# When the rows of the third and fourth expert pair are gathered: split over two up stages, or all in the second pair's

## The chip, the cores and the metric

The kernel runs on one core of a Trainium2 chip. The metric is the device time of one execution in microseconds (us), lower is better. The core has a matrix engine (TensorE, PE in the profile; its weight loads are PEld), VectorE (DVE), ScalarE (ACT), GpSimd (POOL) and a sync engine (SP), which issues most of the DMA transfers here. Matrix products are written to PSUM, which has eight banks per partition; the other engines copy from there to SBUF, the working memory.

## What is computed

One inference step of a decoder layer: 256 prompt tokens and 32 sample tokens of width 1024 pass a recurrent mixer, a layer norm, and then a mixture of experts in which every token is sent to 4 of 32 experts. Almost all of the time goes into the experts:

```python
gate = xb @ wg[e] + bg[e]
up = xb @ wu[e] + bu[e]
gate = jnp.minimum(gate, SWIGLU_LIMIT)
up = jnp.clip(up, -SWIGLU_LIMIT, SWIGLU_LIMIT)
glu = gate * jax.nn.sigmoid(gate * SWIGLU_ALPHA)
return ((up + 1.0) * glu) @ wd[e] + bd[e]
```

Here xb are the rows of the tokens that were sent to expert e. The result is multiplied by the token's gate weight, summed over the token's experts, and followed by a gated input embedding and a last layer norm. Each of the three matrices of an expert is 1024 x 1024 in float32, 4 MiB.

## The kernel before

The first 240 us or so hold the input norm, the projections, the recurrent mixer and the router. After that the experts run in 16 pairs, p = 0 to 15. A pair has three stages: gate, up and down. Each stage is a product of eight steps over the contraction (`products`, k = 0 to 7), for two experts side by side in the array and two halves of the output. After each step a function `after_k` may put other work into PE's stream: `beside_gate`, `beside_up`, `beside_down`.

The weights stream from memory through six places of 2 MiB. SP issues the loads in the order of their use; ahead of each it waits until PE has used up what lay in that place (`part_free`: either the semaphore for the first half of a stage or the one for the end of a stage). PE waits for the landing of the two loads of each half stage before steps 0 and 4.

A pair needs its tokens' rows transposed, as the left operand. They are picked by a product with a one-hot matrix: `gather` issues, for one slice k of the width, six matmuls with the three bf16 parts of two token tiles and a seventh for the sample tokens. For pairs 2 and later this is done for four experts, so two pairs, at a time: `later_rows(p, n)` gathers one slice, 256 columns wide, into bank 6 or 7 (a unit, below), and ScalarE's `copy_rows` copies it to SBUF. Eight units make the rows for two pairs; the up stage of an even pair does units 0 to 3, that of the odd pair after it units 4 to 7. In each of these stages unit 0 stands after step 5 and the other three after step 7. A unit waits for the one-hot matrix (`OH_ok`), and for its bank: the first two for VectorE's sums of the pair before, which use the same banks (`cb_added`), later ones for the copy two units back (`xTe_ok`).

After the up stage VectorE forms the hidden activations (`up_half`, lines 2267 and 2271, out y_s) in two halves, PE transposes them (`h_transposes`, line 1283), ScalarE copies the transposes (`copy_h`), and the down stage begins. Beside the next pair's gate stage `combine_split` (line 1216) spreads the outputs over the tokens in banks 6 and 7, and VectorE adds them (`add_shares`, line 2239). ScalarE goes, per pair, through: splitting the outputs of the pair before, the sigmoid, four row copies, `copy_h`, the gate weights. VectorE makes the one-hots of the next four experts (`one_hot`) after all units of the present four are gathered, in the odd pair.

Of the kernel before, what the change touches and what calls it, by code (L numbers as in the profile page):

```python
# [18 lines left out]
KT = D // P  # L19
# [98 lines left out]
def trunk_step(nc, a, o):  # L118
# [16 lines left out]
    with ExitStack() as ctx:  # L135
# [545 lines left out]
        def _(pe):  # L681
# [491 lines left out]
            def gather(k0, nk, bank, c0, w):  # L1173


                for k in range(k0, k0 + nk):
                    out, cols_k = ps[:, bank, (k - k0) * w:(k - k0 + 1) * w], slice(k * P, (k + 1) * P)
                    for i in range(2):
                        for q in range(3):
                            mm(out, xb[:, i, q, cols_k], OH[:, i, c0:c0 + w], start=i == 0 and q == 0, stop=False)  # L1180
                    last = mm(out, xb_s[:, cols_k], OH[0:3 * NS, 2, c0:c0 + w], start=False, stop=True)
                last.then_inc(S["rows_mm"], 1)
# [106 lines left out]
            def beside_gate(p, k):  # L1289


                if p == 0:
                    if k in (1, 3):
                        if k == 1:
                            pe.wait_ge(S["OH_ok"], 1)
                            pe.wait_ge(S["st_ok"], 2)
                        gather(2 * (k - 1), 4, 4 + k // 2, 128, 128)
                    if k == 3:
                        pe.wait_ge(S["xTe_ok"], 2)
                    if k == 5:  # L1300
                        pe.wait_ge(S["GW_ok"], 1)
                        gates_to_rows(6)
                    if k == 6:
                        pe.wait_ge(S["GW_ok"], 2)
                        gates_to_rows(7)
                elif p == LAST:
                    if k == 1:
                        for half in range(2):
                            h_transposes(LAST - 1, half, 4 + half)
                elif 2 <= k <= 6:  # L1310
                    n = k - 2
                    if n == 0:
                        pe.wait_ge(S["z_by_dve"], 2 * p)
                        pe.wait_ge(S["OT_ok"], p)
                    if n < 2:
                        pe.wait_ge(S["xTe_ok"], 4 + 4 * min(p, GATHERS))
                        if p == BIAS_PAIR + 1:
                            pe.wait_ge(S["bias_added"], 5)
                        if p >= PLE_PAIR0:
                            pe.wait_ge(S["xr_ok"], min(p - PLE_PAIR0 + 1, KT))  # L1320
                        if p > PLE_PAIR0:
                            pe.wait_ge(S["ple_added"], 5 * (min(p - PLE_PAIR0, KT) + (p > PLE_LAST)))
                        if p == 1:
                            pe.wait_ge(S["GT_ok"], 2)
                            pe.wait_ge(S["OT_ok"], 2)
                    else:
                        pe.wait_ge(S["cb_added"], 5 * (p - 1) + n - 1)
                    combine_split(n, OT[(p - 1) % 3])

            def later_rows(p, n):  # L1330

                g = p // 2 + 1
                pe.wait_ge(S["OH_ok"], g + 1)
                if n < 2:
                    pe.wait_ge(S["cb_added"], 5 * p)
                    if p == 0:
                        pe.wait_ge(S["GT_ok"], 2)
                        pe.wait_ge(S["OT_ok"], 2)
                else:
                    pe.wait_ge(S["xTe_ok"], 4 + 4 * p + n - 1)  # L1340
                gather(4 * (p % 2) + n, 1, 6 + n % 2, 0, 256)

            def beside_up(p, k):


                if p == BIAS_PAIR and k == 2:
                    all_gates()
                if p < GATHERS and k == 5:
                    if p == BIAS_PAIR:
                        pe.wait_ge(S["pT_ok"], 2)  # L1350
                    later_rows(p, 0)
                if p < GATHERS and k == KT - 1:
                    for n in range(1, 4):
                        later_rows(p, n)
                if p == PLE_LAST and 1 <= k <= 5:
                    ple_product(KT, k - 1)
                if p == LAST and k == KT - 1:
                    pe.wait_ge(S["x_whole"], 3)
                    x_to_bank(2)
                    x_to_bank(3)  # L1360
# [82 lines left out]
        def _(act):  # L1443
# [253 lines left out]
            for p in range(NPAIR):  # L1697
# [15 lines left out]
                if p == BIAS_PAIR:  # L1713
                    act.wait_ge(S["pt_mm"], 2)
                    f(gates_T[:, :], ps[0:NE, 6, 0:NT], ACT.Copy).then_inc(S["pT_ok"], 1)
                for n in range(4):
                    if p < GATHERS:
                        k = 4 * (p % 2) + n
                        if p == 0 and n == 0:
                            act.wait_ge(S["st_out"], 16 * 7)  # L1720
                        copy_rows(4 + 4 * p + n, rows_x((p // 2 + 1) % 2, k).unsqueeze(1), ps[:, 6 + n % 2, 0:256])
                copy_h(p, *((hTe_last, 0) if p == LAST else (hTe, 4 if p == LAST - 1 else 0)))
                if p < GATHERS:
                    copy_gates(p + 2, 2)
# [733 lines left out]
```

## Time and profile before

| | us |
|---|---|
| median of 3 runs | 1198.09 |
| lowest and highest | 1197.76, 1199.85 |
| span of the profiled execution | 1199.7 |
| PE busy | 1128.7 |
| VectorE busy | 401.0 |
| ScalarE busy | 208.3 |
| moved by DMA | 442.20 MB, mean 369 GB/s |

The profile is of one execution. The page gives busy times, a strip of 40 slices of the span, and the chain of work that ended last: followed back from the last instruction, each step to what released it. Other views used here: windows give the busy time of each engine, the granted clock of PE (1.00 is 2.4 GHz) and the DMA rate in chosen stretches; the timeline lists instructions in order of time, with the idle time before each and what ended it; a line's view gives for its DMA issues the time from issue to landing. All times are from the start of the span.

### The profile page before, as it was taken

Reading aid. Unit: us, or ns where it says so; the run is one execution under the profiler, and the core shown is the slowest. Engines: PE = TensorE matmul, PEld = TensorE weight load, DVE = VectorE, ACT = ScalarE, POOL = GpSimd, SP = SyncE. Lnnn points to the kernel's source line nnn. Section 1 sums busy time; section 2 is a strip of 40 time slices with the busy share of each in tenths; the row PEclk is TensorE's granted clock in tenths of the full one; section 3 lists DMA queues with packets and bytes.
Section 4 is the critical chain, followed back from the end, with each engine's and each line's share of the span. In section 5 each row is a group of like instructions: output and inputs, shape, how many; then the busy total and the mean of one; then the engine's idle time right before and its main releaser. Section 6 shows DMA issues by size and latency. Waiting matters only on the chain.

```text
span 1199.7 us, 13344 instructions
## 1 busy us (share of the span) xinstructions
PE 1128.7 (94%) x5741; PEld 476.1 (40%) x5756; DVE 401.0 (33%) x626; ACT 208.3 (17%) x390; POOL 57.2 (5%) x69
## 2 busy tenths in 40 slices
PE   6899999999999999999999999999999999999996
PEld 5677775644333332333333333333333333232331
DVE  6976445642222123222222222222222322212213
ACT  4345332511010110010101010101010101020011
POOL 2200241200000000000000000000000000000000
PEclk9999999999999999999999999999999999999998
DMA  9652227699999999999999999999999999999994
GB/s 318 209 178 70 71 75 249 273 361 414 428 429 428 428 429 428 428 428 429 413 430 428 429 426 430 427 429 426 428 423 430 421 430 426 428 428 428 411 423 155
DMA packets 44636, 442.20 MB, mean 369 GB/s; under 512 B 5104, under 2 KB 5536, under 8 KB 18464
## 3 DMA queue, kind: packets, MB, share of 16 engines
q1 hardware_dynamic: 39712, 425.67, 85.0%
q0 software_dynamic: 4864, 15.64, 4.1%
q8 instruction: 48, 0.79, 0.3%
q14 instruction: 12, 0.10, 0.0%
HBM read 436.56 MB, written 4.73 MB: 368 GB/s over the span
## 4 chain that ended last, share of the span: by engine, by line
PE 62%; DMA 26%; DVE 7%; issue 1%; ACT 1%; SPq 1%; POOL 1%; DVEq 0%
PE ps L1240 39%; DMA four<-in_w_up 20%; PE ps L734 6%; DMA four<-in_w_gate 5%; PE ps L1125 3%; PE ps L1007 2%; DVE y_s L2271 2%; PE ps L1180 1%; PE ps L1216 1%; PE ps L762 1%; PE ps L1283 1%; DVE h_s L2267 1%; DMA V<-in_p_sample 1%; PE ps L1129 1%; PE ps L1234 1%
## 5 line engine op out<-in xcount | busy, mean ns | idle before, releaser
L1240 PE MATMUL ps<-ring,hTe 128*64 128x512 f32 x688 | 207.0, 599 | 5.1 <-issue 5.1
L1240 PE MATMUL ps<-four,xTe 128*64 128x512 f32 x608 | 181.4, 611 | 10.2 <-DMA four<-in_w_up 10.2
L1240 PE MATMUL ps<-ring,xTe 128*64 128x512 f32 x400 | 128.9, 598 | 1.4 <-DMA four<-in_w_gate 1.4
L734 PE MATMUL ps<-xT,ring 128*128 128x288 f32 x448 | 117.7, 420 | 5.0 <-ACT rows L1447 2.4
L1240 PE MATMUL ps<-four,xTe1b 128*64 128x512 f32 x352 | 112.5, 600 | 8.7 <-DMA four<-in_w_up 8.7
L1240 PEld LDWEIGHTS ps<-ring,hTe 128*64 128x64 f32 x688 | 59.1, 136 | 122.5 <-issue 122.0
L1240 PE MATMUL ps<-four,hTe 128*64 128x512 f32 x256 | 106.6, 599 | 0.0
L734 PEld LDWEIGHTS ps<-xT,ring 128*128 128x128 f32 x448 | 86.1, 196 | 31.2 <-issue 3.0
L2267 DVE TENSOR_SCALAR h_s<-ps 128x512 f32<-128x512 f32 x32 | 21.8, 683 | 193.5 <-PE ps L1240 193.5
L1240 PEld LDWEIGHTS ps<-four,xTe 128*64 128x64 f32 x608 | 51.2, 139 | 79.6 <-issue 79.4
L2239 DVE TENSOR_TENSOR xs<-xs,ps 128x512 f32<-128x512 f32 x56 | 38.5, 687 | 117.6 <-PE ps L1216 117.6
L1240 PE MATMUL ps<-four,xTe1a 128*64 128x512 f32 x272 | 68.8, 624 | 5.3 <-DMA four<-in_w_gate 5.3
L1240 PE MATMUL ps<-ring,xTe1b 128*64 128x512 f32 x160 | 68.1, 601 | 2.9 <-DMA four<-in_w_up 1.9
L2244 DVE SCALAR_TENSOR_TENSOR y_s<-ps,slot_gate,z 128x1024 f32<-128x1024 f32 x15 | 19.3, 1284 | 132.1 <-ACT z L1447 132.1
L1240 PEld LDWEIGHTS ps<-ring,xTe 128*64 128x64 f32 x400 | 35.7, 136 | 65.2 <-issue 65.2
L1447 ACT ACTIVATE h_s<-g_s 128x1024 f32<-128x1024 f32 x16 | 16.9, 1056 | 250.9 <-DVE g_s L2257 250.9
L1240 PE MATMUL ps<-ring,xTe1a 128*64 128x512 f32 x240 | 57.6, 597 | 0.0
L1216 PE MATMUL ps<-z,OT 128*32 128x256 bf16 (+1 forms) x345 | 53.5, 327 | 2.4 <-issue 2.4
L1180 PE MATMUL ps<-OH,xb 128*128 128x256 bf16 (+1 forms) x432 | 53.0, 267 | 1.3 <-DVE OH L2208 1.3
L1180 PEld LDWEIGHTS ps<-OH,xb 128*128 128x128 bf16 x432 | 37.5, 101 | 29.7 <-issue 25.9
L2285 DVE TENSOR_TENSOR ple<-ple,ps 128x512 f32<-128x512 f32 x32 | 22.0, 687 | 78.1 <-PE ps L1125 66.6
L1240 PEld LDWEIGHTS ps<-four,xTe1b 128*64 128x64 f32 x352 | 31.1, 136 | 39.4 <-issue 39.4
(446 smaller groups left out, 1087.5 us busy)
## 6 DMA issues: line engine op xcount, KB each, us to landing
four<-in_w_gate SPq DMA_DIRECT2D x44, 2048.0 KB, 17.6
ring<-in_w_down SPq DMA_DIRECT2D x41, 2048.0 KB, 15.8
four<-in_w_up SPq DMA_DIRECT2D x33, 2048.0 KB, 15.9
ring<-in_w_up SPq DMA_DIRECT2D x31, 2048.0 KB, 15.1
ring<-in_w_gate SPq DMA_DIRECT2D x18, 2048.0 KB, 12.6
four<-in_w_down SPq DMA_DIRECT2D x13, 2048.0 KB, 18.0
ring<-in_w_in SPq DMA_DIRECT2D x28, 512.0 KB, 5.7
ring<-in_w_down SPq DMA_DIRECT2D x10, 1024.0 KB, 16.3
```

The source lines that it names most:

```text
L734: last = mm(ps[:, bank, 0:NT], w, xT[:, k, :], start=k == 0, stop=k == KT - 1)
L1007: last = mm(out, (HA if k < H else HB)[:, k % H, t0:t0 + r], w[:, c], start=k == 0, stop=k == KT - 1)
L1125: last = mm(out, xT2[n % 2][:, t0:t0 + r], ple_w[n % 2][:, c], start=True, stop=True)
L1180: mm(out, xb[:, i, q, cols_k], OH[:, i, c0:c0 + w], start=i == 0 and q == 0, stop=False)
L1216: last = mm(out, ot[:, t0:t0 + r], z[q][:, c], start=q == 0 and bank is None, stop=q == 2 and bank is None)
L1240: last = mm(ps[64 * q:64 * q + 64, bank0 + half, :], lhs(k, q), weights(stage, k, q)[:, half * 512:(half + 1) * 512], start=w == 2 and k = ...
L1447: return nc.scalar.activation(out, in_, func, **kw)
L2239: tt(x, x, ps[:, CB_BANKS[n], 0:512 if i < 2 else QW], ALU.add).then_inc(S["cb_added"], 1)
L2244: stt(y_s[:, :], ps[:, 4:6, :].rearrange("p b n -> p (b n)"), slot_gate[:, p % 3:p % 3 + 1], z[0][:, :], ALU.mult, ALU.subtract).then_inc( ...
L2267: ts(h_s[:, c], ps[:, 2 + half, :], LIMIT, -LIMIT, ALU.min, ALU.max).then_inc(S["u_ok"], 1)
L2271: stt(by_row(y_s[:, :])[:, 64 * half:64 * half + 64, :], h_s[:, c].rearrange("r (p k) -> r p k", k=KT), 1.0, g_s[:, c].rearrange("r (p k) ...
L2285: last = tt(sum_, sum_, new, ALU.mult if n == KT else ALU.add)
```

## The change

The up stage of the first pair no longer gathers anything. That of the second pair gathers all eight units: one after each of steps 1 to 6, and two after step 7. In later pairs nothing is changed. ScalarE's copies follow: none in the first pair, eight in the second; its wait for the output of the recurrent states, whose buffers the rows take over, moves to the second pair. The second pair's gate stage no longer waits for row copies of the first pair, and its units count their waits anew.

```diff
--- before.py
+++ after.py
@@ -1313,7 +1313,8 @@
                         pe.wait_ge(S["z_by_dve"], 2 * p)
                         pe.wait_ge(S["OT_ok"], p)
                     if n < 2:
-                        pe.wait_ge(S["xTe_ok"], 4 + 4 * min(p, GATHERS))
+                        if p != 1:
+                            pe.wait_ge(S["xTe_ok"], 4 + 4 * min(p, GATHERS))
                         if p == BIAS_PAIR + 1:
                             pe.wait_ge(S["bias_added"], 5)
                         if p >= PLE_PAIR0:
@@ -1333,23 +1334,23 @@
                 pe.wait_ge(S["OH_ok"], g + 1)
                 if n < 2:
                     pe.wait_ge(S["cb_added"], 5 * p)
-                    if p == 0:
-                        pe.wait_ge(S["GT_ok"], 2)
-                        pe.wait_ge(S["OT_ok"], 2)
                 else:
-                    pe.wait_ge(S["xTe_ok"], 4 + 4 * p + n - 1)
-                gather(4 * (p % 2) + n, 1, 6 + n % 2, 0, 256)
+                    pe.wait_ge(S["xTe_ok"], (4 if p == 1 else 4 + 4 * p) + n - 1)
+                gather(n if p == 1 else 4 * (p % 2) + n, 1, 6 + n % 2, 0, 256)
 
             def beside_up(p, k):
 
 
                 if p == BIAS_PAIR and k == 2:
                     all_gates()
-                if p < GATHERS and k == 5:
+                if p == 1 and k >= 1:
+                    for n in (k - 1, k) if k == KT - 1 else (k - 1,):
+                        later_rows(1, n)
+                if 2 <= p < GATHERS and k == 5:
                     if p == BIAS_PAIR:
                         pe.wait_ge(S["pT_ok"], 2)
                     later_rows(p, 0)
-                if p < GATHERS and k == KT - 1:
+                if 2 <= p < GATHERS and k == KT - 1:
                     for n in range(1, 4):
                         later_rows(p, n)
                 if p == PLE_LAST and 1 <= k <= 5:
@@ -1713,12 +1714,12 @@
                 if p == BIAS_PAIR:
                     act.wait_ge(S["pt_mm"], 2)
                     f(gates_T[:, :], ps[0:NE, 6, 0:NT], ACT.Copy).then_inc(S["pT_ok"], 1)
-                for n in range(4):
+                if p == 1:
+                    act.wait_ge(S["st_out"], 16 * 7)
+                for n in range((0, 8, 4)[min(p, 2)]):
                     if p < GATHERS:
-                        k = 4 * (p % 2) + n
-                        if p == 0 and n == 0:
-                            act.wait_ge(S["st_out"], 16 * 7)
-                        copy_rows(4 + 4 * p + n, rows_x((p // 2 + 1) % 2, k).unsqueeze(1), ps[:, 6 + n % 2, 0:256])
+                        k = n if p == 1 else 4 * (p % 2) + n
+                        copy_rows((4 if p == 1 else 4 + 4 * p) + n, rows_x((p // 2 + 1) % 2, k).unsqueeze(1), ps[:, 6 + n % 2, 0:256])
                 copy_h(p, *((hTe_last, 0) if p == LAST else (hTe, 4 if p == LAST - 1 else 0)))
                 if p < GATHERS:
                     copy_gates(p + 2, 2)
```

## Rows read from the trace of the kernel before

**Rows 1.** The page: busy us and share, GB/s by slice, shares of chain.

```profile
PE 1128.7 (94%) x5741; PEld 476.1 (40%) x5756; DVE 401.0 (33%) x626; ACT 208.3 (17%) x390; POOL 57.2 (5%) x69
...
GB/s 318 209 178 70 71 75 249 273 361 414 428 429 428 428 429 428 428 428 429 413 430 428 429 426 430 427 429 426 428 423 430 421 430 426 428 428 428 411 423 155
...
PE 62%; DMA 26%; DVE 7%; issue 1%; ACT 1%; SPq 1%; POOL 1%; DVEq 0%
```

**Rows 2.** Windows of 60 us: length, busy by engine, PEclk, DMA share, GB/s.

```profile
300.00:360.00 60.00, 56.92 (x281) 20.71 (x281) 15.07 (x20) 6.23 (x11) 0.00 (x0) 1.00 1.01 428
```

**Rows 3.** The windows of 2 us between 226 and 346 us, two of sixty.

```profile
260.00:262.00 2.00, 2.00 (x12) 0.48 (x10) 0.56 (x1) 1.32 (x2) 0.00 (x0) 1.00 0.37 147
...
290.00:292.00 2.00, 2.00 (x12) 0.86 (x10) 0.00 (x0) 0.00 (x0) 0.00 (x0) 1.00 0.91 281
```

**Rows 4.** The waits of PE over the span: us in total, times, longest us.

```profile
PE ps L1240 <- DMA four<-in_w_up: 20.8, 13, 2.7
```

**Rows 5.** The chain in order of time: start us, us, what.

```profile
329.88 19.55 DMA four<-in_w_gate
...
357.95 20.76 DMA four<-in_w_up
...
1122.81 15.79 DMA four<-in_w_up
```

**Rows 6.** Line L451, 200 to 210 us: its one load, from issue to landing.

```profile
DMA to landing us min/median/max: 7.3/7.3/7.3
```

**Rows 7.** The timeline of SP, 321 to 350 us: start us, us, what xcount.

```profile
329.51 0.80 SPq L451 DMA_DIRECT2D four<-in_w_gate  x2
341.12 0.33 SPq L451 DMA_DIRECT2D ring<-in_w_gate  x1
...
348.03 0.80 SPq L451 DMA_DIRECT2D ring<-in_w_up  x2
```

**Rows 8.** Timeline of PE, first pair: start us, us, what, [idle before].

```profile
272.29 0.83 PE L1180 MATMUL ps<-OH,xb 128*128 128x256 bf16 x6
...
273.16 0.64 PE L1240 MATMUL ps<-four,xTe 128*64 128x512 f32 x1
...
276.75 0.83 PE L1180 MATMUL ps<-OH,xb 128*128 128x256 bf16 x6
...
277.52 0.82 PE L1180 MATMUL ps<-OH,xb 128*128 128x256 bf16 x6
...
279.53 1.09 PE L1283 MATMUL ps<-cf,y_s 128*128 128x128 f32 x8 [0.31 <-DVE y_s L2271]
```

**Rows 9.** The timeline of PE, second pair's up stage to third pair's.

```profile
314.46 7.09 PE L1240 MATMUL ps<-ring,xTe 128*64 128x512 f32 x32
...
332.16 1.10 PE L1283 MATMUL ps<-cf,y_s 128*128 128x128 f32 x8 [0.31 <-DVE y_s L2271]
...
349.57 5.37 PE L1240 MATMUL ps<-four,xTe1a 128*64 128x512 f32 x24 [1.03 <-DMA four<-in_w_gate]
...
359.34 0.61 PE L1240 MATMUL ps<-ring,xTe1b 128*64 128x512 f32 x1 [1.03 <-DMA four<-in_w_gate]
...
378.85 3.65 PE L1240 MATMUL ps<-four,xTe1b 128*64 128x512 f32 x16 [2.47 <-DMA four<-in_w_up]
```

**Rows 10.** The timeline of DVE, 311 to 332 us.

```profile
312.18 0.42 DVE L2239 TENSOR_TENSOR xq<-xq,ps 128x256 f32<-128x256 f32 x1 [1.64 <-PE ps L1216]
```

**Rows 11.** The windows around one fall of the granted clock.

```profile
404.00:408.00 4.00, 2.05 (x10) 0.46 (x6) 1.28 (x1) 1.11 (x1) 0.00 (x0) 1.00 1.00 430
408.00:411.30 3.30, 3.13 (x8) 1.11 (x10) 1.23 (x1) 1.06 (x1) 0.00 (x0) 0.50 1.01 432
```

**Rows 12.** The timeline of SP, 280 to 300 us.

```profile
288.54 0.33 SPq L451 DMA_DIRECT2D four<-in_w_gate  x1
295.40 0.80 SPq L451 DMA_DIRECT2D ring<-in_w_up  x2
```

**Rows 13.** Line L451, 288.4 to 289 us: its one load, from issue to landing.

```profile
DMA to landing us min/median/max: 12.1/12.1/12.1
```

## The prediction

> **What bounds the kernel now.** I read the page's busy shares and its chain of waits first, then the windows of 60 us, then the chain in order of time, the weight loads' issue times and TensorE's own waits. The page alone misleads: PE is busy 94% of the span, and the chain gives 62% to PE and 26% to DMA [rows 1]. The windows tell which of the two sets the pace. From 300 to 360 us PE has 3 us to spare while the DMA engines are busy for the whole stretch at 428 GB/s [rows 2], and the slices of the page show that rate until the last few [rows 1]. The lost DMA time lies earlier: 147 GB/s at 260 to 262 us, and once more a dip to 281 GB/s at 290 to 292 us [rows 3]. PE, on the other hand, waits for weights over and over: 13 times, 20.8 us in total, for the up weights alone [rows 4].
>
> Being in the chain does not make a release late. The load of 2048 KB that SP issued at 329.88 us took 19.55 us to land, at 349.43; those of 357.95 and 1122.81 us took 20.76 and 15.79 us [rows 5]. A load that had the engines to itself took 7.3 us [rows 6]. At 428 GB/s [rows 2] 2048 KB (2.097 MB) are 4.90 us of transfer, so about 2.4 us are fixed and everything above 7.3 us is queueing behind earlier loads. A load keeps the stream full if it is issued 2.4 us before the load ahead of it lands. I call what is left of that time its reserve. The load of 341.12 us [rows 7] stands behind the one that lands at 349.43, so it could have been issued as late as 347.0: its reserve is 5.9 us. A later PE costs nothing until it eats such a reserve. An earlier PE gains nothing either, since the load only queues longer.
>
> **What the change moves in the first pair.** A gather unit is six matmuls and one more; between two steps of the product it takes 273.16 - 272.29 = 0.87 us. After the last step three units run back to back from 276.75 us, 0.77 us each, and then PE still waits 0.31 us for VectorE's y_s before the transposes at 279.53 [rows 8]. So these three units cost nothing today: they cover a VectorE chain that begins when the product ends. Taking the four units out gains 0.87 us; the other three leave 3 x 0.77 + 0.31 = 2.62 us of PE idle ahead of the transposes, and what is late next is VectorE. ScalarE's four copies leave the first pair too; they are short, and the hidden-state copy behind them waits for the transposes anyway. The wait for the state outputs moves with them to the second pair.
>
> **In the second pair.** Six units (n = 0 to 5) now stand ahead of the last step, where one stood: 5 x 0.87 = 4.35 us more before VectorE can begin. Two units stand behind it instead of three, which only lengthens the wait for y_s from 0.31 to 1.08 us, with the transposes still tied to VectorE (332.16 us before [rows 9]). Net lateness of PE at the end of that up stage, with the 0.87 us gained before: 4.35 - 0.87 = **3.48 us**.
>
> The waits that are added cost nothing. The four first steps of the stage took 7.09 us from 314.46 us [rows 9], so step 1 ends at 318.0, or 317.1 with the 0.87 us gained; there the first unit is issued. It needs the shares of the first pair added, and VectorE's last of these adds starts at 312.18 us and takes 0.42 [rows 10]. Unit n needs the copy of unit n - 2, which has two whole steps and a unit to run, over 4 us. Behind these waits on PE stands the rest of the up product, and behind that y_s, so a miss would show at once as idle time ahead of a gather. The removed wait in the gate stage held nothing: the copies it waited for follow units that ended at about 279 us [rows 8], with the whole down stage in between. On DVE the one-hots of the next four experts wait for the eighth unit, as before, and move with it; they have the down stage to get done. SP and POOL issue no instruction that is moved; SP's waits for freed buffers are all that shifts.
>
> **Where 3.48 us go.** Of the loads that the late stage releases, the two from 329.51 us on come 3.48 us later (the second of them, at 329.88, had queued 19.55 - 7.3 = 12.2 us, the first one transfer less) and the next at 341.12 + 3.48 = 344.6, with 2.4 us of its reserve left; that of 348.03 comes at 351.5, behind a load whose landing PE awaits only at 359.34 [rows 5, 7, 9]. So no load starts late, and the weights land when they did. PE reaches the third pair late, but there it used to wait: 1.03 us for the gate weights ahead of 349.57, 1.03 us ahead of 359.34, 2.47 us ahead of 378.85 [rows 9]. 3.48 - 1.03 = 2.45, then 1.42, then nothing: at 378.85 us PE stands where it stood. The sum over the kernel is **0**.
>
> The bounds. An idle PE may also drop its clock: with a wait ahead of it the stretch from 408 to 411.3 us ran at 0.50, which is 1.2 GHz [rows 11], while after the 2.47 us ahead of 378.85 the matmuls ran on at the usual pace (3.65 us for 16, beside 5.37 us for 24 before [rows 9]). So the new 2.62 us may bring such a stretch or not. One costs 3.30 x 0.5 = 1.65 us of PE. In the first pair it turns the 0.87 us gained into 0.78 us lost, and the load of 295.40 us stands behind that of 288.54 [rows 12], which took 12.1 us [rows 13], so it has 288.5 + 12.1 - 2.4 - 295.4 = 2.8 us in reserve. At 341.12 it makes 5.13 us of 5.9. Only a second one, in the second pair, gets through: 3.48 + 3.30 = 6.78, which is **0.9 us** over the reserve, and that is my upper bound. The lower bound is the dip at 290 us: (428 - 281) x 2 / 428 = **0.7 us**, if the release 0.87 us earlier filled it. I take 0, because the loads around that dip are queued for over 10 us and the clock stretches don't reach the reserve.
>
> **Against the run.** The profiled execution has a span of 1199.7 us, the three runs 1197.76 to 1199.85 with a median of 1198.09; the change of 0 is the same for both, so the forecast is 1198.1 us.
>
> **The rivals.** Changes below 0.2% (2.4 us) can't be told from none here.
> 1. Slower, short of buffers. If a load were held by its buffer and not by the stream, the up stage of the second pair would pass its lateness on: each later load issued 3.48 us late lands 3.48 us late, and the end with it: 1198.1 + 3.5 = 1201.6 us. It decides once the lateness at 341.12 us is well above 5.9 us or the waits of the third pair are no longer there. For it: SP does wait for PE before nearly every load, and PE's wait ahead of the up weights recurs 13 times [rows 4]. Against it: those very weights queued 20.76 us instead of 7.3 [rows 5, 6]. Chance 0.08. The Trainium skill, Perfetto Trace Analysis, Optimization Strategy, reads a gap that repeats on the engine that should be saturated as a possible sign that the next tile finds no room in SBUF; by that rule the sum would be this 1201.6 us, and the trace disagrees as far as the queueing of 20.76 us goes.
> 2. Faster. All four units of the first pair count (0.87 + 3 x 0.77 = 3.2 us) and those of the second hide, with PE setting the end: 1194.9 us. Against it are the 0.31 us for which PE already waits behind the three units [rows 8] and the second pair's up stage, where no wait stands before the last step. Chance 0.04.
> 3. The dip at 290 us is filled: 1197.4 us, chance 0.04, within 0.2%.
> 4. That the change doesn't do what it says (units held by the copies, so that they bunch at the end as before) would leave PE where it was: again 1198.1 us, counted with the forecast.
>
> **How the numbers follow.** Forecast 0.84 at 1198.1. Its own scatter is that of the runs, 1.76 us above the median at most and, I assume, as much below: 1196.3. Upward the upper bound is added: 1199.85 + 0.9 = 1200.8. Rivals 1 and 2 are left out of the range, 0.12 in all. Within 0.2%: 0.84 + 0.04 = 0.88; slower 0.08; faster 0.04.
>
> **What would show it.** After the change: an idle of about 2.6 us ahead of the first pair's transposes; the second pair's transposes near 335.6 us; the load of 341.12 near 344.6; no idle, or less, ahead of 349.57 and 359.34; and the wait for the up weights that ended at 378.85 us ending there again within some tenths. If that last time is later by more than 1 us, the reserve was smaller than I read it, and rival 1 holds. If it is earlier, rival 3 does.

## The result, and the profile after

| | before | changed |
|---|---|---|
| first comparison, five executions each, median us | 1199.75 | 1202.81 |
| lowest and highest | 1197.76, 1200.98 | 1200.26, 1205.28 |
| ratio, 95% interval | | 1.0026, 1.0014 to 1.0038 |
| all executions, later ones too: count, median | 126, 1199.89 | 28, 1200.61 |
| their mean, standard deviation | 1199.66, 1.3 | 1200.93, 2.8 |
| their lowest and highest | 1196.27, 1202.78 | 1196.64, 1207.73 |
| profiled execution, its span | not on record, 1199.7 (first profile); 1198.56, 1196.7 (before_again) | 1200.63, 1198.7 |

The forecast was 1198.1 us, no change. The first comparison said 3 us slower; two repeats of it (below) gave 1.0004 and 1.0006, neither of them distinguishable from 1. Over all executions the changed kernel loses 0.7 us by the median and 1.3 us by the mean, the latter known to 0.5 us or so with such a scatter. Its scatter is twice as wide and it has a tail: six of its 28 executions lie at or above 1202.81 us, none of the 126 of the kernel before lies above 1202.78. The profiles are each of one execution, so they show a mechanism and not that tail.

Page of the changed kernel, the lines that answer to [rows 1]:

```profile
PE 1129.4 (94%) x5756; PEld 474.0 (40%) x5756; DVE 402.0 (34%) x626; ACT 208.4 (17%) x390; POOL 57.2 (5%) x69
...
GB/s 318 207 181 71 71 87 269 287 346 404 428 412 430 428 429 428 428 428 428 426 429 429 428 427 428 430 429 427 429 427 429 426 429 425 429 428 428 410 423 141
...
PE 64%; DMA 25%; DVE 7%; issue 1%; ACT 1%; SPq 1%; POOL 1%; DVEq 0%
```

Nothing here tells the two kernels apart: the same busy shares, the same stream of 428 GB/s. The lines that do are in the timeline of PE of the changed kernel, first pair to third (start us, us, engine, line, operation and tile, count, idle before and what ended it). All its times are about 2.4 us lower than in [rows 8, 9], as the first pair's up stage begins at 258.85 us here and at 261.30 before.

```profile
276.01 1.34 PE L1283 MATMUL ps<-cf,y_s 128*128 128x128 f32 x8 [2.67 <-DVE y_s L2272]
277.15 0.88 PE L1187 MATMUL ps<-cf,GW 128*128 128x128 f32 x3
278.09 4.64 PE L1240 MATMUL ps<-two,hTe 128*64 128x512 f32 x16
282.55 3.61 PE L1240 MATMUL ps<-four,hTe 128*64 128x512 f32 x16
...
315.72 0.83 PE L1180 MATMUL ps<-OH,xb 128*128 128x256 bf16 x6
...
318.46 0.83 PE L1180 MATMUL ps<-OH,xb 128*128 128x256 bf16 x6
...
334.93 1.09 PE L1283 MATMUL ps<-cf,y_s 128*128 128x128 f32 x8 [1.06 <-DVE y_s L2272]
...
351.23 5.37 PE L1240 MATMUL ps<-four,xTe1a 128*64 128x512 f32 x24
...
377.43 3.65 PE L1240 MATMUL ps<-four,xTe1b 128*64 128x512 f32 x16 [0.48 <-DMA four<-in_w_up]
```

The new idle times are those forecast: 2.67 us ahead of the first pair's transposes (2.62 forecast), 1.06 ahead of the second's (1.08). Of the third pair's three waits [rows 9] the two for gate weights are gone and 0.48 us is left of the 2.47. That last product, which should have stood where it was, begins 377.43 - 258.85 = 118.6 us after the first pair's up stage; 378.85 - 261.30 = 117.6 before, so it is 1.0 us later (2.2 in again2, below), the limit at which the prediction said that rival 1 holds. And PE is later than forecast from early on: from the start of the first pair's up stage to the second pair's transposes it takes 334.93 - 258.85 = 76.08 us, and 332.16 - 261.30 = 70.86 before, so 5.2 us more instead of 3.48. Two things make that up. The row at 278.09 shows the first: 16 matmuls take 4.64 us where the next 16 take 3.61. The windows behind the wait say why (length, busy by engine, PEclk, DMA share, GB/s, of the changed kernel):

```profile
273.00:276.00 3.00, 0.34 (x2) 0.00 (x0) 2.89 (x4) 0.00 (x0) 0.00 (x0) 1.00 1.02 431
276.80:280.10 3.30, 3.23 (x12) 1.61 (x12) 0.92 (x2) 1.60 (x4) 0.00 (x0) 0.50 0.99 422
280.20:283.00 2.80, 2.80 (x16) 0.94 (x14) 0.00 (x0) 0.00 (x0) 0.00 (x0) 1.00 1.03 433
```

PE is almost idle for 3 us, then the granted clock is 0.50, which is 1.2 GHz, and then 1.00 again. The second is the unit inside the product. A step with a unit takes 318.46 - 315.72 = 2.74 us and a step alone 7.09 / 4 = 1.77 [rows 9], so a unit costs 0.97 us there. The forecast had taken 0.87, the distance from the unit's start to the next step's.

SP's timeline of the changed kernel shows the loads that answer to [rows 7]:

```profile
332.29 0.80 SPq L451 DMA_DIRECT2D four<-in_w_gate  x2
343.89 0.33 SPq L451 DMA_DIRECT2D ring<-in_w_gate  x1
...
350.80 0.80 SPq L451 DMA_DIRECT2D ring<-in_w_up  x2
```

and the line's view of 332.2 to 333 us, its two loads, from issue to landing:

```profile
DMA to landing us min/median/max: 10.8/13.0/15.3
```

The second of these loads was issued at 332.7 and landed 15.3 us later, at about 347.9. The load of 343.89 us stands behind it, so it had 347.9 - 2.4 - 343.9 = 1.6 us in reserve, against 5.9 before. In this execution that load was not late; with 1200.63 us it is a middling one of the changed kernel. The experiments ask where the reserve goes, and whether losing it is what the changed kernel pays for.

### The profile page after: what moved, and what is told of

The parts are those of the page before. It is cut to its first block, busy times and chain, and to the rows that moved or that the text cites. A ratio compares the mean times of both kernels' runs of the same rounds, so it can differ in the third digit from the quotient of the medians.

```text
span 1198.7 us, 13357 instructions
## 1 busy us (share of the span) xinstructions
PE 1129.4 (94%) x5756; PEld 474.0 (40%) x5756; DVE 402.0 (34%) x626; ACT 208.4 (17%) x390; POOL 57.2 (5%) x69
## 4 chain that ended last, share of the span: by engine, by line
PE 64%; DMA 25%; DVE 7%; issue 1%; ACT 1%; SPq 1%; POOL 1%; DVEq 0%
PE ps L1240 40%; DMA four<-in_w_up 19%; PE ps L734 6%; DMA four<-in_w_gate 5%; PE ps L1125 3%; PE ps L1007 2%; DVE y_s L2272 2%; PE ps L1216 2%; PE ps L1180 2%; PE ps L762 1%; PE ps L1283 1%; DVE h_s L2268 1%; PE ps L1234 1%; PE ps L1129 1%; DMA V<-in_p_sample 1%
## 5 line engine op out<-in xcount | busy, mean ns | idle before, releaser
L1240 PE MATMUL ps<-four,xTe 128*64 128x512 f32 x608 | 179.9, 606 | 13.2 <-DMA four<-in_w_up 11.7
L734 PE MATMUL ps<-xT,ring 128*128 128x288 f32 x448 | 115.1, 413 | 4.5 <-ACT xT L1448 2.1
L1216 PE MATMUL ps<-z,OT 128*128 128x512 bf16 (+1 forms) x360 | 56.9, 329 | 0.0
```

What stands on the lines that cost most here:

```text
L734: last = mm(ps[:, bank, 0:NT], w, xT[:, k, :], start=k == 0, stop=k == KT - 1)
L1216: last = mm(out, ot[:, t0:t0 + r], z[q][:, c], start=q == 0 and bank is None, stop=q == 2 and bank is None)
L1240: last = mm(ps[64 * q:64 * q + 64, bank0 + half, :], lhs(k, q), weights(stage, k, q)[:, half * 512:(half + 1) * 512], start=w == 2 and k = ...
```

## Experiments

Each comparison is with executions of the kernel before on the same chip. The reserve is that of the load that answers to the one of 341.12 us [rows 7]; "between" is from the first pair's transposes to the second's, 52.63 us before [rows 8, 9]; "stream" is from PE's first product of the experts to the landing of the fourth pair's second gate load, 408.03 - 242.36 = 165.7 us before. In the texts written ahead of the runs, the load at which the segment of the stream starts is called the first pair's last prefetched gate load: it is the second pair's first gate load (issued at 269.32 us before); the segment ends with the landing of the fourth pair's second gate load.

| kernel | idle in the first pair, us | half clock behind it, us | between | reserve | stream, us | ratio, 95% interval |
|---|---|---|---|---|---|---|
| before | 0.31 | none | 52.63 | 5.9 | 165.7 | 1 |
| before_again | 0.31 | none | 52.63 | 5.1 | 164.9 | 0.9998, 0.9989 to 1.0007 |
| changed (first) | 2.67 | 3.4 | 58.92 | 1.6 | 166.8 | 1.0026, 1.0014 to 1.0038 |
| again | 2.68 | 6.8 | 60.28 | 0.3 | 167.7 | 1.0004, 0.9988 to 1.0020 |
| again2 | 2.68 | 6.8 | 60.33 | -0.8 | 167.9 | 1.0006, 0.9991 to 1.0021 |
| fill | 0.30 | none | 57.73 | 0.8 | 165.4 | 1.0004, 0.9996 to 1.0013 |
| fill2 | 0.30 | none | 57.73 | 0.7 | 165.3 | 1.0007, 0.9995 to 1.0019 |
| order | 0.31 | none (3.4 in the second pair) | 55.66 | 2.0 | 166.4 | 1.0008, 0.9998 to 1.0018 |
| bunch | 2.69 | 6.8 | 57.98 | 2.7 | 166.7 | 0.9996, 0.9986 to 1.0007 |
| some | 2.68 | 6.8 | 62.66 | 0.9 | 171.0 | 1.0034, 1.0023 to 1.0046 |
| twice | 2.68 | 6.8 | 65.36 | -2.2 | 172.8 | 1.0040, 1.0025 to 1.0056 |
| shift | 0.31 | none | 52.62 | 4.8 | 164.6 | 0.9993, 0.9983 to 1.0003 |
| lead | none | none | 58.20 | 0.4 | 162.4 | 0.9976, 0.9964 to 0.9988 |
| lead_bunch | none | none | 55.70 | 2.6 | 162.2 | 0.9972, 0.9962 to 0.9981 |

**again, before_again**: the two kernels as they are.

> The changed kernel once more. Theory R (reserve): the second pair's up stage leaves TensorE some 3.5 to 5.1 us late, which eats the reserve of the load that follows it in executions whose weight stream is ahead; the time is again 1 to 3 us above the kernel before (ratio 1.001 to 1.003), and the profile has a load near 344 us with less than 2 us of reserve. Theory S (scatter): the change costs nothing, and the 3 us were scatter of the first 240 us and of single stalls of the stream; the ratio falls within 0.999 to 1.001.

> The kernel before, taken as if it were a changed one, to see how far two sets of runs of the same program stand apart. Both theories: ratio 1.000. If it comes out beyond 0.002 from 1, a difference of 3 us says nothing and theory S gains.

The changed kernel: 1200.59 us, median of 11 (1196.70 to 1207.73). The kernel before against itself: 1199.93, median of 11. The 3 us of the first comparison are not there, as theory S had it; the tail is, and the reserve is 0.3 us, as theory R had it.

**fill**: the changed kernel with three gathers whose results nobody uses put back behind the first pair's last step (`False`: no other engine is told of them).

```diff
+                if p == 0 and k == KT - 1:
...
+                    for n in range(3):
+                        gather(n, 1, 6 + n % 2, 0, 256, False)
```

> The changed kernel with three gather units put back behind the last step of the first pair's up stage, as cover for the wait for VectorE; their result goes unused. They cost TensorE no time, since it waits there anyway. Theory R with the clock: the fall of the granted clock behind the first pair's wait (1.7 us) goes, so TensorE is 3.5 us late and not 5.1, and 1 to 2 us of the loss come back (1.000 to 1.001 of the kernel before). Theory R without the clock: as the changed kernel. Theory S: 1.000, as the changed kernel.

With PE covered again the wait is 0.30 us and no half-clock stretch follows. What is left is the spread units alone: 57.73 - 52.63 = 5.10 us, of which 5 x 0.97 = 4.85 are the five units more ahead of the last step. Against that the changed kernel's stretches cost 58.92 - 57.73 = 1.2 us where there was one of 3.4 us, and 2.5 and 2.6 us where there were 6.8 us (again, again2). The time is that of the changed kernel within the intervals, which all three theories allow. So the stretch, as a term of PE's lateness, is shown; whether it is what the time pays for is taken up at fill2.

**twice**: every one of the second pair's eight units is issued twice, the first result being overwritten.

```diff
+                if p == 1:
+                    gather(n, 1, 6 + n % 2, 0, 256, False)
```

> The changed kernel with each of the second pair's eight gather units issued twice (the second overwrites the first), to make TensorE later: six units ahead of the last step by 0.77 us more each, and two behind it of which about 1.1 us are hidden, in all some 5 us on top of 3.5 to 5.1. Theory R: TensorE is 8.5 to 10.2 us late at the load near 344 us, whose reserve was 5.9 us before; 2.6 to 4.3 us of the weight stream are lost on top, ratio to the kernel before 1.003 to 1.005, and the profile shows a gap of that size between two landings. Theory S, with the reserve as read: the same 2.6 to 4.3 us against the kernel before, while the changed kernel itself stands at 1.000.

Slower by 0.4%, as expected: 1205.72 us. Between the transposes PE takes 65.36 - 52.63 = 12.7 us more, and from the start of the first pair's up stage 82.53 - 70.86 = 11.7 us, where 8.5 to 10.2 had been expected. The stream now breaks twice. The windows of this kernel show both breaks (the last column is GB/s):

```profile
338.00:340.00 2.00, 2.00 (x14) 0.85 (x11) 1.40 (x2) 0.00 (x0) 0.00 (x0) 1.00 0.04 16
...
350.00:352.00 2.00, 2.00 (x12) 0.83 (x10) 0.00 (x0) 0.00 (x0) 0.00 (x0) 1.00 0.32 131
```

The loads of 339.35 and 351.20 us were issued 2.1 and 2.2 us after the last moment that would have kept the stream full, and the two gaps are of 2.0 and 2.1 us. At these two loads the lateness beyond the reserve is passed on in full: this is rival 1's mechanism, from the point at which rival 1 said that it decides. The two gaps are 4.1 of the 5.7 us by which the median is slower; the rest was not traced to single loads.

**again2**: the changed kernel once more, beside three others.

> The changed kernel a third time, beside the three kernels below. Theory R (TensorE is 3.5 us late plus 1.7 us for each stretch at half clock, against a reserve of the weight stream of 2 us above that or less): most executions within 1 us of the kernel before, some 3 to 7 us above it, median ratio 1.000 to 1.001. Theory P (a lasting cost of some 3 us, as the first comparison read): ratio 1.002 to 1.003 again.

1200.76 us, median of 12 (1196.64 to 1205.84). The ratio is theory R's; the scatter is not, since only two of the twelve lie within 1 us of the kernel before, four lie 1.6 to 2.9 us below it and six 1.8 to 6.3 above. Its profile shows the changed kernel past the reserve. PE's timeline of it, and its windows:

```profile
278.89 1.97 PE L1283 MATMUL ps<-cf,y_s 128*128 128x128 f32 x8 [2.68 <-DVE y_s L2272]
...
339.22 1.09 PE L1283 MATMUL ps<-cf,y_s 128*128 128x128 f32 x8 [1.06 <-DVE y_s L2272]
```

```profile
278.50:285.10 6.60, 6.14 (x21) 3.35 (x23) 1.26 (x3) 1.70 (x4) 0.00 (x0) 0.50 1.00 427
...
348.00:350.00 2.00, 2.00 (x12) 0.85 (x10) 0.00 (x0) 0.00 (x0) 0.00 (x0) 1.00 0.71 180
```

The same idle time, a stretch twice as long, and the stream falls to 180 GB/s just where the third pair's third gate load is 0.8 us late: SP's timeline has that load at 348.18 us, and the one ahead of it lands at 349.8: 349.8 - 2.4 - 348.2 = -0.8.

```profile
348.18 0.33 SPq L451 DMA_DIRECT2D ring<-in_w_gate  x1
```

**order**: the kernel before, with the second pair's own four units after its steps 1 to 4 and the first pair's where they were.

```diff
-                if p < GATHERS and k == 5:
+                if p == 1 and 1 <= k <= 4:
+                    later_rows(1, k - 1)
+                if p < GATHERS and p != 1 and k == 5:
...
-                if p < GATHERS and k == KT - 1:
+                if p < GATHERS and p != 1 and k == KT - 1:
```

> The kernel before with one thing of the change: the second pair keeps its own four units, but has them one behind each of steps 1 to 4; the first pair keeps its four. Three more units stand ahead of the last step, so TensorE is 2.6 us late, with an idle of about 2.6 us ahead of the second pair's transposes (up to 3.4 us more if the clock falls there). Theory R: 2.6 to 6.0 us against a reserve of 5.9 us, ratio 1.000. Theory P: if the interleaving itself is what costs, 1.002 or more.

Nothing stands behind the second pair's last step here, and the wait appears there, with its stretch. PE's timeline of this kernel, then its window:

```profile
335.47 1.28 PE L1283 MATMUL ps<-cf,y_s 128*128 128x128 f32 x8 [2.69 <-DVE y_s L2273]
```

```profile
336.30:339.50 3.20, 3.13 (x12) 1.51 (x12) 1.41 (x3) 1.56 (x4) 0.00 (x0) 0.50 1.01 430
```

The time is 1200.54 us. So the stretch goes with the wait of 2.7 us, in whichever pair it stands, and not with the missing gathers of the first pair.

**some**: as twice, for units 0 to 2 alone.

```diff
+                if p == 1 and n < 3:
+                    gather(n, 1, 6 + n % 2, 0, 256, False)
```

> The changed kernel with three of the eight units issued twice (the second overwrites the first): 3 x 0.77 = 2.3 us on top of TensorE's lateness of 5.2 to 6.9 us in the two profiles, so 7.5 to 9.2 us. Theory R: over the reserve by 1.6 to 3.3 us, ratio to the kernel before 1.0015 to 1.003, between the changed kernel and the one with all eight twice (1.004). Theory P: 2.3 us above the changed kernel only if TensorE sets the pace everywhere, 1.004 or more.

1203.68 us, 0.34% slower, between the changed kernel and twice. The ratio lies between the two theories' (at most 1.003, at least 1.004), and its interval takes in both, so it does not decide between them. From the start of the first pair's up stage to the second pair's transposes PE takes 79.83 - 70.86 = 9.0 us more, as expected. In its profile the reserve is -0.2 us at the third pair's first gate load and 0.9 at its third one, which would make almost nothing of the 4 us; yet the stream column has 171.0 us, 5 to 6 us more than before, and the windows show the stream broken there:

```profile
336.00:338.00 2.00, 2.00 (x18) 1.29 (x14) 1.97 (x3) 0.38 (x1) 0.00 (x0) 1.00 0.81 262
338.00:340.00 2.00, 0.93 (x9) 0.67 (x7) 1.24 (x2) 0.38 (x1) 0.00 (x0) 1.00 0.68 270
```

The third pair's first gate load lands 7.37 us behind the one ahead instead of 4.9. So near zero the reserve as reckoned here is no sharp edge: it can be short by 2 us.

**shift**: the kernel before, with the eight narrow units of the second pair's rows moved from the first pair's gate stage to steps 0 and 2 of its up stage.

```diff
                 if p == 0:
-                    if k in (1, 3):
...
-                        gather(2 * (k - 1), 4, 4 + k // 2, 128, 128)
...
+                if p == 0 and k in (0, 2):
...
+                    gather(2 * k, 4, 4 + k // 2, 128, 128)
```

> The kernel before, with another gather moved: the eight narrow units that pick the second pair's rows go from the first pair's gate stage (after steps 1 and 3) to its up stage (after steps 0 and 2), and ScalarE's two copies behind the first sigmoid. If the stream sets the end and lost 4 to 5 us between 254 and 270 us because loads waited for buffers that the gate stage frees, those loads come 1.7 to 3.3 us earlier and the end with them: 1.5 to 2.6 us faster, ratio 0.998 to 0.999, with reserves later that are smaller by as much. If TensorE sets the end: ratio 1.000, as the work is the same.

1198.92 us, 0.9993: not distinguishable from no change. The first half of the up stage got the time that the gate stage lost, so the load of 269.32 us, which waits for that half, came no earlier: 268.91 - 241.95 = 26.96 us after PE's first product, and 269.32 - 242.36 = 26.96 before.

**fill2**: fill once more.

> The changed kernel with the three covering units in the first pair once more (their result goes unused). Its first profile had no fall of the clock behind the first pair's wait, and 125.0 us between the landing of the first pair's last prefetched gate load and that of the fourth pair's, against 126.3 to 128.5 in the three profiles of the changed kernel and 124.2 and 125.0 before. Theory C (the clock is the second half of the cost: TensorE is 3.5 us late without the fall, 5.2 to 6.9 with it): again no half-clock stretch between 270 and 300 us, 124 to 125.5 us, no execution 5 us above the kernel before, ratio below that of the changed kernel, 0.9995 to 1.0005. Theory L (lateness alone): as the changed kernel, 1.0005 to 1.001 with single executions above 1203.

1199.76 us, 1.0007. Both intervals take in 1: the spread units, without any half-clock stretch, cost less than 0.2%. By the ratio theory L has it, by the rest theory C: no half-clock stretch, no execution above 1202.78 us, and a segment of 125.5 us (125.0 in fill), beside 126.3, 128.2 and 128.5 in the changed kernel's three profiles and 124.2 and 125.0 before. The stream column, which starts at PE's first product, says the same: 165.4 and 165.3 us with the cover, 166.8 to 167.9 without, 164.9 and 165.7 before. The medians and means of the two do not differ by more than chance, but the scatter does: a standard deviation of 1.5 us in the 23 executions of fill and fill2, 2.8 in the 28 of the changed kernel. So what the stretch adds is seen in the profiles and in the scatter, and not in the median.

**bunch**: the changed kernel with the second pair's units placed as in other pairs, unit 0 after step 5 and the rest, units 1 to 7, after step 7.

```diff
-                if p == 1 and k >= 1:
-                    for n in (k - 1, k) if k == KT - 1 else (k - 1,):
+                if p == 1 and k in (5, KT - 1):
+                    for n in range(1, 8) if k == KT - 1 else (0,):
```

> The changed kernel with the second pair's eight units placed as units stand elsewhere: the first behind step 5, the other seven behind step 7. Only one unit stands ahead of the end of the product, and of the 7 x 0.77 = 5.4 us behind it 2.6 us cover the wait for VectorE, so TensorE is 5.4 - 2.6 - 0.9 = 1.9 us late where the changed kernel is 3.5 us late; the first pair's wait, and the fall of the clock there (1.7 or 3.4 us), stay. Theory R: 3.6 to 5.3 us of 5.9, so the stream is hardly touched: 1.000, no execution far above the rest, and 124 to 126 us between the two landings. If the placing in the second pair plays no part: as the changed kernel.

1199.41 us, 0.9996, and a segment of 125.2 us, both as expected. One execution, the profiled one, does lie far above the rest, at 1204.11 us; there PE's first product starts at 244.09 us, 1.7 us later than in the first profile of the kernel before, and behind it the stream takes 166.7 us. Seven units behind the last step cover the whole of VectorE's chain, so no idle time stands ahead of the second pair's transposes, and the reserve is 2.7 us although the first pair's stretch is 6.8 us long. Its PE timeline has those transposes, and the third pair's wait for up weights, which is back at 1.48 us:

```profile
338.19 1.04 PE L1283 MATMUL ps<-cf,y_s 128*128 128x128 f32 x8
...
381.63 3.65 PE L1240 MATMUL ps<-four,xTe1b 128*64 128x512 f32 x16 [1.48 <-DMA four<-in_w_up]
```

**lead**: the changed kernel, with the eight narrow units of the second pair's rows moved from the first pair's gate stage to the place that the change left empty, behind step 7 of its up stage. ScalarE's copies of them go behind its first sigmoid, VectorE's next one-hots behind its y_s.

```diff
-                    if k in (1, 3):
...
-                        gather(2 * (k - 1), 4, 4 + k // 2, 128, 128)
...
+                if p == 0 and k == KT - 1:
...
+                    for n in range(2):
+                        gather(4 * n, 4, 4 + n, 128, 128)
```

> The changed kernel with the second pair's narrow units (eight, 3.3 us) taken out of the first pair's gate stage and put behind the last step of its up stage, where the changed kernel leaves TensorE idle for 2.6 us; VectorE's one-hots and ScalarE's copies follow them. TensorE gains up to 3.3 us in the gate stage and pays 0.7 us back behind the up stage, so it is 2.6 us earlier from there and some 0.9 us late after the second pair instead of 3.5, without a fall of the clock. The first pair's loads come 1.7 to 3.3 us earlier, and the 4 to 5 us that the stream lost between 254 and 276 us shrink. If the stream sets the end: 2 to 4 us faster than the kernel before, 0.997 to 0.9985, with reserves after the second pair of only 1 us. If the later reserves swallow it: 0.999 to 1.000.

1196.44 us, 0.9976, as expected: faster than both kernels by more than the measurement's uncertainty. Two things happen. The units cover VectorE's chain, so the first pair's transposes start without idle time and no half-clock stretch follows (PE's timeline of lead):

```profile
273.16 1.04 PE L1283 MATMUL ps<-cf,y_s 128*128 128x128 f32 x8
...
331.36 1.09 PE L1283 MATMUL ps<-cf,y_s 128*128 128x128 f32 x8 [1.06 <-DVE y_s L2273]
```

And the gate stage is 3.6 us shorter (15.9 us to the up stage's first matmul, 19.5 before), so that SP issues the next loads sooner and the hole in the stream that stood at 260 us, 147 GB/s [rows 3], is gone (windows of lead):

```profile
258.00:260.00 2.00, 2.00 (x12) 0.59 (x10) 1.59 (x2) 0.03 (x1) 0.00 (x0) 1.00 1.03 426
260.00:262.00 2.00, 2.00 (x12) 0.72 (x10) 0.00 (x0) 0.00 (x0) 0.00 (x0) 1.00 1.04 438
```

From PE's first product to the landing of the second pair's first gate load it takes 277.23 - 240.29 = 36.9 us (36.8 in lead_bunch); it took 283.79 - 242.36 = 41.4 before, 39.9 in before_again and 39.4 to 40.5 in the changed kernel's three profiles. The stream is ahead by 2.4 to 4.6 us from there, and what follows takes as long as ever: 915.9 us from that landing to the end, 917.4 in lead_bunch, and 915.9 and 917.7 in the two profiles of the kernel before. The cover alone (fill) and the gate stage's units moved into the up stage (shift) gained nothing clear of 1, so the gain goes with the earlier loads.

**lead_bunch**: both edits.

> The lead kernel, and in the second pair unit 0 after step 5 and units 1 to 7 after step 7, as in the bunch kernel. Both edits in one. The lead kernel alone measured 0.9976 of the kernel before; its load of the third pair's third gate part had 0.4 us of reserve left. Theory (lateness costs only what it takes beyond the reserve): the bunched units free about 2 us of PE ahead of that load, its reserve rises to between 2 and 3 us, no 1.06 us wait is left ahead of the second pair's transposes, and the time falls by what overrun there still was, 0 to 1 us: ratio 0.997 to 0.9976. Rival (PE's time there counts in full): 2 us less, ratio 0.996. If spread units were the better place once the first pair is full: ratio 0.9976 or above, up to 0.999.

1196.65 us, 0.9972: lead's time, as the theory had it; the rival's 0.996 lies just outside the interval. Between the transposes PE takes 58.20 - 55.70 = 2.5 us less, the reserve rises from 0.4 to 2.6 us, and neither the time nor the stream notices: 125.4 us from the second pair's first gate load to the fourth pair's second, 125.5 in lead. PE's timelines show where the 2.5 us stay, first that of lead, then that of lead_bunch:

```profile
373.36 3.65 PE L1240 MATMUL ps<-four,xTe1b 128*64 128x512 f32 x16
```

```profile
375.20 3.65 PE L1240 MATMUL ps<-four,xTe1b 128*64 128x512 f32 x16 [2.51 <-DMA four<-in_w_up]
```

The third pair's up product begins 373.36 - 273.16 = 100.20 us after the first pair's transposes in the one and 375.20 - 275.02 = 100.18 in the other; lead gets there without a wait, lead_bunch waits 2.51 us for the weights. As long as something of the reserve is left, 2.5 us of PE are worth nothing here.

## Why the prediction went wrong, point by point

**The bound.** Right in the main. The stream sets the pace from the second pair on, and PE's lateness is free until a reserve is used up: lead against lead_bunch shows the free part, twice the other. That an earlier PE gains nothing holds only there: in the first pair, where the stream still runs dry, lead gained 3.4 us by it.

**The first pair, without its units.** Right in the idle time (2.67 us for 2.62), wrong in what it brings. This is the step that failed: "the new 2.62 us may bring such a stretch or not", priced at 0 or 1.65 us, with a second one, in the second pair, only as the upper bound. All seven profiles with an idle time of 2.67 to 2.69 us there (six in the first pair, one in the second) show a half-clock stretch right behind it, of 3.4 us in two and 6.8 us in five, and none of the seven without that idle time (lead_bunch, lead, fill, fill2, shift and the two of the kernel before) shows one at either pair's transposes. It cost 1.2 us of PE for the short one and about 2.6 us for the long one, where 1.65 had been reckoned. The reason given for leaving it open set one case without a fall, the 2.47 us ahead of 378.85 us [rows 9], against one with [rows 11]. The trace of the kernel before had six idle times of PE of more than 2 us between 240 and 1180 us, and four of them were followed by half clock. PE's timeline of that kernel has the other four (16 matmuls take 3.65 us at full clock, 24 take 5.37):

```profile
498.91 5.35 PE L1240 MATMUL ps<-four,xTe 128*64 128x512 f32 x16 [2.50 <-DMA four<-in_w_up]
557.52 5.35 PE L1240 MATMUL ps<-four,xTe 128*64 128x512 f32 x16 [2.47 <-DMA four<-in_w_up]
1040.67 3.65 PE L1240 MATMUL ps<-four,xTe 128*64 128x512 f32 x16 [2.66 <-DMA four<-in_w_up]
1069.99 7.07 PE L1240 MATMUL ps<-four,xTe1a 128*64 128x512 f32 x24 [2.11 <-DMA four<-in_w_gate]
```

So two in three was the better price from the first, and the length of the idle time alone did not tell which.

**The second pair's units.** The count was right, the price not: 0.97 us for one inside the product, so 4.85 us for five instead of 4.35, and 5.10 measured. What the first pair gains was also more, 18.23 - 17.16 = 1.07 us from the start of its up stage to its transposes instead of 0.87, so without a stretch PE is 5.10 - 1.07 = 4.0 us late instead of 3.48.

**The lateness.** Forecast 3.48 us, and 6.78 as the most. From the start of the first pair's up stage it was 5.2 us in the first profile and 77.50 - 70.86 = 6.6 in again2: the bound was the usual case.

**The reserve.** 5.9 us was read from one execution; another of the same kernel has 5.1. Taking 5.2 to 6.6 off the 5.9 leaves 0.7 to -0.7, and the profiles have 1.6, 0.3 and -0.8. The reserve of the load of 295.40 us, 2.8 us before, is used up by the long stretch as well: 0.2 and 0.5 us are left in again and again2, 2.8 and 2.6 in fill and fill2. So the change ended at the edge that the prediction had marked for rival 1, and some executions are past it. Rival 1 had the mechanism and too small a chance, but its 3.5 us, the whole lateness passed on, needs a reserve that is already empty: the loss is 0.7 us by the median, 1.3 by the mean. The Trainium skill's rule that stood beside it (Perfetto Trace Analysis, Optimization Strategy), that a gap repeating on the engine that should be saturated can mean that the next tile finds no room, does not fit the waits that do repeat, those of [rows 4]: lead_bunch has one of 2.51 us where lead has none, and the same time. A load held back by its place did break the stream in twice and again2 at the third pair's gate loads, but those are single gaps.

**The waits that moved.** Right: no idle time stands ahead of any gather, and SP and POOL show nothing new.

**The starting time.** 1198.09 us was the median of three executions; that of 126 is 1199.89. Of the 2.5 us between the forecast and the changed kernel's median over all executions, 1.8 are this, and 0.7 the change; the first comparison's 1202.81 lies another 2.2 us higher, which the 23 later executions do not repeat: that part was bad luck and no step of the sum. The range ended at 1200.8 us because the scatter of three executions had been taken for that of the kernel; it misses the first comparison's 1202.81 and holds the later 1200.59 and 1200.76.

**What stays open.** No execution of the changed kernel above 1202.71 us was profiled, so the tail was not. It goes with the clock: of the 28 executions of the changed kernel the six with a mean granted clock of 0.991 or more took 1196.64 to 1198.25 us, the nine at 0.986 or less 1198.69 to 1207.73, median 1202.66. In 121 executions of the kernel before the 17 at 0.991 or more took 1196.59 to 1201.11 and the 12 at 0.986 or less 1198.67 to 1202.78. That fits a kernel that has lost its reserve, and pays for each stretch at half clock where the other one absorbs it; but the mean does not tell where the clock fell, and between 240 and 1180 us each profile of the changed kernel has as much time at half clock as those of the kernel before, 13.7 us, so it is argued and not shown. Nor can the loss in time be shared out between the units' spread and the stretch: fill (spread alone), bunch (a stretch without the spread) and order (a stretch, and three units more ahead of the last step) each lie within 0.1% of the kernel before. A part of every kernel's scatter has nothing to do with the change: PE's first product of the experts starts between 239.1 and 244.1 us in the 14 profiles, and the two of the kernel before, 3.0 us apart in their spans, are 3.2 us apart there. And in the profile of again the segment of the stream is 128.2 us long with 0.3 us of reserve left, 3 us more than in lead with 0.4 (at the load that answers to 295.40 us the two have 0.2 and 2.1); single stalls of about 1 us stand in every profile, and which of them made this one was not settled.

## What to carry to other kernels

Where a stream of loads sets the pace, work out for each load how late it could have been issued, and hold every microsecond that an edit puts on the computing engine against that number, in more than one execution; a term that you would put at "may or may not" belongs in the sum when the reserve is no larger than it, and the trace at hand may hold enough cases to say how often. Work that stands behind a product may be covering another engine's chain: taking it away leaves an idle time of its length, and here the clock fell behind that. If it has to go, put other work in its place, best some taken from a stage that it lengthens and in which the stream still runs dry.

## What the runs showed of the hardware that was not expected

- The granted clock fell to 0.50 behind each of seven idle times of PE of 2.67 to 2.69 us, for 3.4 or 6.8 us, though PE was busy on both sides of the idle time. Over all 14 profiles PE has 80 idle times of more than 2 us between 240 and 1180 us; 49 are followed by half clock, and all but one of the 50 half-clock stretches there stand behind one of them (that one behind 1.96 us). The longer stretch of the seven made the way from one pair's transposes to the next 2.5 to 2.6 us longer than fill's, the shorter one 1.2.
- A gather of seven small matmuls costs 0.77 us in a row of gathers [rows 8] and 0.97 between two steps of a product of larger ones.
- The time of one and the same program lay between 1196.27 and 1202.78 us in 126 executions. A median of three or five is off by a microsecond or two, as the first comparison's 3 us and the forecast's starting time both show.
